# State-space decays from split running sums in one matmul, the mask as a second, exponentials read from the banks

### What does this kernel compute?

```python
def step(state, inp):
    xk, dtk, bk, ck = inp
    acum = jnp.cumsum(dtk * a, axis=1)
    seg = acum[:, :, None] - acum[:, None, :]
    decay = jnp.exp(jnp.where(causal[None, :, :, None, None], seg, -jnp.inf))
    cb = jnp.einsum('btgn,bsgn->btsg', cf, bf)
    xdt = xf * dtk[..., None]
    y_diag = jnp.einsum('btsgr,bsgrp->btgrp', cb[..., None] * decay, xdt)
    y_off = jnp.einsum('btgn,bgrpn->btgrp', cf, state) * jnp.exp(acum)[..., None]
    ...
```

### What does the change do?

Once, before the rounds, the running sums of all heads are transposed (three transposes), and split into a rounded high part and a remainder that lie on different partitions of one operand (`decay_of`, in `zeros`, and `decay_mov`). Per group, ScalarE scales `decay_of` by a column that keeps the group's partitions, into `decay_stat`. One fp32r matmul of 512 columns, `decay_stat` with `decay_mov`, then gives the differences of the sums of all four heads of a block. For the two diagonal blocks a matmul of `after` (-2^100 above the diagonal) with the identity adds the mask in the same bank. ScalarE takes the exponentials straight from banks 4 and 3. The third block uses bank 4 again, after the first exponential. C·B moves to bank 5 and is multiplied unmasked. The subtractions and the masked copy `CBm` on VectorE go.

```diff
--- before.py
+++ after.py
@@ -29,6 +29,7 @@
 F32R = mybir.dt.float32r
 I32 = mybir.dt.int32
 AXX = mybir.AxisListType.X
+AXXY = mybir.AxisListType.XY
 
 P = 128
 T = 256
@@ -126,6 +127,9 @@
 
         _, hT, hT_hi, hT_lo = phase(w_hi_dense=((SPLIT, SLOT), F32R), hT=((KD, T), F32), hT_hi=((KD, T), F32R),
                                     hT_lo=((KD, T), F32R))
+        _, decay_mov, decay_stat, after, ident_r = phase(
+            w_hi_again=((SPLIT, SLOT), F32R), decay_mov=((TT, REP, P), F32R), decay_stat=((2, 3, P), F32R),
+            after=((P,), F32R), ident_r=((P,), F32R))
         w_hi = sb("w_hi", [P, HI, SLOT], F32R)
         slot_loaded = [sem(f"slot_loaded{r}") for r in range(RING)]
         hi_ready = sem("hi_ready")
@@ -200,9 +204,9 @@
         f_hT_hi, f_hT_lo = phase(f_hT_hi=((KF, T), F32R), f_hT_lo=((KF, T), F32R))
         f_sg, f_hh = xs[:, 0].rearrange("p (t n) -> p t n", t=TT), xs[:, 1].rearrange("p (t n) -> p t n", t=TT)
 
-        z, y, acc, Xdt, arg, M, CBm, sq_out, U = phase(
+        z, y, acc, Xdt, arg, M, sq_out, U = phase(
             z=((G, TT, 256), F32), y=((G, TT, 256), F32), acc=((4, T), F32),
-            Xdt=((TT, REP * 64), F32), arg=((3, REP, P), F32), M=((3, REP, P), F32), CBm=((3, P), F32),
+            Xdt=((TT, REP * 64), F32), arg=((3, REP, P), F32), M=((3, REP, P), F32),
             sq_out=((TT, 256), F32), U=((4, T + 3), F32))
 
         XC = xs[:].rearrange("p t (a b) -> p (t a b)", b=T).rearrange("p (s a b) -> p s a b", s=2, b=T)
@@ -215,6 +219,11 @@
             m_sg=((2, 512), F32), m_hh=((2, 512), F32), m_hT_hi=((KF, P), F32R), m_hT_lo=((KF, P), F32R),
             xgT_hi=((KD, P), F32R), xgT_lo=((KD, P), F32R), xg=((D,), F32), yg=((D,), F32),
             gain_row=((D,), F32), cmp8=((2, TT, E * E), F32))
+        part_masks = sm[:].rearrange("p a b c -> p (a b c)")
+        top, bot, not_bot, upper, lower = (part_masks[:, i:i + 1] for i in range(5))
+        of_head, of_group = part_masks[:, 8:8 + REP], part_masks[:, 16:16 + G]
+        decay_of = zeros[:, 0:3 * P].rearrange("p (b s) -> p b s", b=3)
+
         bank = [ctx.enter_context(nc.psum_tensor(f"bank{i}", [P, 512], F32)) for i in range(8)]
         FIRST_AT = [(2, 0), (2, 1), (3, 0), (3, 1), (4, 0), (4, 1), (5, 0), (6, 0)]
         first_rows = [bank[b][:, P * a:P * (a + 1)] for b, a in FIRST_AT]
@@ -259,8 +268,10 @@
             sem, ("f_gate", "f_up", "f_silu", "f_h", "f_T", "f_Tsb"))
         c_dt, c_nabs, c_e, c_u1, c_ln, c_ea, c_dtA, c_acol, c_z, c_zs = map(
             sem, ("c_dt", "c_nabs", "c_e", "c_u1", "c_ln", "c_ea", "c_dtA", "c_acol", "c_z", "c_zs"))
-        c_proj, c_u, c_pad, c_conv, c_xc, c_xT, c_cb, c_abc, c_xd, c_arg, c_exp, c_m, c_y, c_yadd = map(
-            sem, ("c_proj", "c_u", "c_pad", "c_conv", "c_xc", "c_xT", "c_cb", "c_abc", "c_xd", "c_arg",
+        c_sums, c_sumsT, c_parts, c_stat, c_abx, c_exp0 = map(
+            sem, ("c_sums", "c_sumsT", "c_parts", "c_stat", "c_abx", "c_exp0"))
+        c_proj, c_u, c_pad, c_conv, c_xc, c_xT, c_cb, c_abc, c_xd, c_exp, c_m, c_y, c_yadd = map(
+            sem, ("c_proj", "c_u", "c_pad", "c_conv", "c_xc", "c_xT", "c_cb", "c_abc", "c_xd",
                   "c_exp", "c_m", "c_y", "c_yadd"))
         c_gated, c_sq, c_var, c_sqrt, c_yT, c_yTsb = map(
             sem, ("c_gated", "c_sq", "c_var", "c_sqrt", "c_yT", "c_yTsb"))
@@ -594,12 +605,21 @@
                     ahead(SO0 + 2 * (s - G + 1))
                 g = s - 1
                 if 0 <= g < G:
-                    act.wait_ge(c_arg, g + 1)
-                    act.activation(arg[:, 0:2], arg[:, 0:2], ACT.Exp)
-                    for r in range(REP):
-                        ins = act.activation(arg[:, 2, r], bank[5][:, r * P:(r + 1) * P], ACT.Exp,
-                                             bias=acol[:, 2 * SH + g * REP + r:2 * SH + g * REP + r + 1])
-                    ins.then_inc(c_exp, 1)
+                    if g == 0:
+                        act.wait_ge(c_parts, 1)
+                        act.activation(decay_stat[:, 0], decay_of, ACT.Copy, scale=of_group[:, 0:1]).then_inc(c_stat, 1)
+                    if g >= 1:
+                        act.wait_ge(c_m, g)
+                    act.wait_ge(c_abc, g + 1)
+                    act.activation(arg[:, 0], bank[4][:].rearrange("p (r t) -> p r t", r=REP), ACT.Exp
+                                   ).then_inc(c_exp0, 1)
+                    act.activation(arg[:, 1], bank[3][:].rearrange("p (r t) -> p r t", r=REP), ACT.Exp
+                                   ).then_inc(c_exp0, 1)
+                    act.wait_ge(c_abx, g + 1)
+                    act.activation(arg[:, 2], bank[4][:].rearrange("p (r t) -> p r t", r=REP), ACT.Exp).then_inc(c_exp, 1)
+                    if g + 1 < G:
+                        act.activation(decay_stat[:, (g + 1) % 2], decay_of, ACT.Copy,
+                                       scale=of_group[:, g + 1:g + 2]).then_inc(c_stat, 1)
                 if s < G:
                     ahead(GR0 + 2 * s + 4)
                 g = s - 3
@@ -993,6 +1013,11 @@
             pe.matmul(bank[7][:, 2 * SH:3 * SH], ones[:], dtA[:, 0, :], start=True, stop=True).then_inc(c_acol, 1)
             pe.wait_ge(c_zs, 8)
 
+            pe.wait_ge(c_sums, 1)
+            for b in range(3):
+                ins = pe.transpose(bank[6][:, b * P:(b + 1) * P], M[:, 0, b], ident[:])
+            ins.then_inc(c_sumsT, 1)
+
             def y_transposes(g):
                 pe.wait_ge(c_gated, g + 1)
                 if g >= 1:
@@ -1049,26 +1074,29 @@
 
                     if g >= 1:
                         pe.wait_ge(c_exp, g)
+                    pe.wait_ge(c_stat, g + 1)
                     for t in range(TT):
-                        for r in range(REP):
-                            ins = pe.matmul(bank[4 + t][:, r * P:(r + 1) * P],
-                                            dtA[:, t, g * REP + r:g * REP + r + 1].to_broadcast([P, P]), tri[:],
-                                            start=True, stop=True)
+                        pe.matmul(bank[4 - t][:], after, ident_r.unsqueeze(1).to_broadcast([P, REP, P]),
+                                  start=True, stop=False)
+                        ins = pe.matmul(bank[4 - t][:], decay_stat[:, g % 2, t], decay_mov[:, t], start=False, stop=True)
                     ins.then_inc(c_abc, 1)
                     pe.wait_ge(c_xc, 4 * (g + 1))
                     if g >= 1:
-                        pe.wait_ge(c_xd, 2 * g)
+                        pe.wait_ge(c_xd, g)
                     for t in range(TT):
                         for i in range(2):
                             ins = pe.transpose(bank[2][:, t * T + i * P:t * T + (i + 1) * P],
                                                XC[:, g % 2, i, t * P:(t + 1) * P], ident[:])
                     ins.then_inc(c_xT, 1)
                     B_, C_ = XC[:, g % 2, 2], XC[:, g % 2, 3]
-                    pe.matmul(bank[3][:, 0:T], B_[:, 0:P], C_, start=True, stop=True)
-                    pe.matmul(bank[3][:, T:T + P], B_[:, P:T], C_[:, P:T], start=True,
+                    pe.matmul(bank[5][:, 0:T], B_[:, 0:P], C_, start=True, stop=True)
+                    pe.matmul(bank[5][:, T:T + P], B_[:, P:T], C_[:, P:T], start=True,
                               stop=True).then_inc(c_cb, 1)
+                    pe.wait_ge(c_exp0, 2 * g + 1)
+                    pe.matmul(bank[4][:], decay_stat[:, g % 2, 2], decay_mov[:, 1], start=True, stop=True).then_inc(c_abx, 1)
                 if s == G:
-                    pe.wait_ge(c_xd, 2 * G)
+                    pe.wait_ge(c_xd, G)
+                    pe.wait_ge(c_exp0, 2 * G)
                     for c in range(3):
                         out_product(c, (1,))
             for c in (3, 4):
@@ -1447,6 +1475,16 @@
             ahead(FGU0 + 2)
             inverse(st[:, 1], sqrt_done, 2, inv_ready)
 
+            dve.tensor_reduce(top, ident[:, 0:64], AXX, ALU.add)
+            dve.tensor_reduce(bot, ident[:, 64:P], AXX, ALU.add)
+            quarters = ident[:].rearrange("p (a b c) -> p a b c", a=2, b=2)
+            dve.tensor_reduce(upper, quarters[:, :, 0, :], AXXY, ALU.add)
+            dve.tensor_reduce(lower, quarters[:, :, 1, :], AXXY, ALU.add)
+            dve.tensor_reduce(of_head, ident[:].rearrange("p (j r) -> p r j", r=REP), AXX, ALU.add)
+            dve.tensor_reduce(of_group, ident[:].rearrange("p (q g i) -> p g q i", q=4, g=G), AXXY, ALU.add)
+            dve.drain()
+            dve.tensor_scalar(not_bot, bot, -1.0, None, ALU.mult)
+
             def f_lo(j):
                 for b in range(TT):
                     dve.wait_ge(f_This, 2 * j + b + 1)
@@ -1517,8 +1555,36 @@
 
             dve.tensor_copy(acol[:, 0:2 * SH], bank[7][:, 0:2 * SH])
             dve.drain()
-            dve.tensor_tensor(acol[:, 2 * SH:3 * SH], bank[7][:, 2 * SH:3 * SH], acol[:, 0:SH], ALU.subtract)
-            dve.drain()
```

(53 more changed lines are left out.)

### Where does the old version spend its time?

How to read it: one execution, slowest core, us unless ns; L and a number is a source line. 1 busy time by engine, 2 the same in 40 slices (tenths; PEclk the granted TensorE clock), 3 DMA queues, 4 the chain that set the end, 5 groups by cost and what they waited for, 6 DMA issues and landing times.

```text
span 1610.5 us, 21532 instructions
## 1 busy us (share of the span) xinstructions
PE 1546.4 (96%) x7787; PEld 1306.2 (81%) x7787; DVE 1231.5 (76%) x1066; ACT 1021.3 (63%) x941; POOL 70.5 (4%) x97
## 2 busy tenths in 40 slices
PE   7799999989999989999999999999999999999997
PEld 6678888868899977878888888888888888888885
DVE  4655555444498855888898898898898898898996
ACT  5355444344466734777777777777877777776774
POOL 2006000000000000400000000000000000000020
PEclk9799999999999979999999999999999999999999
DMA  8239955535533322999999999999999999999997
GB/s 311 80 105 382 353 192 177 189 131 169 145 113 105 104 100 103 350 389 366 400 382 377 395 372 378 384 379 371 387 383 366 395 385 375 374 387 384 418 382 294
DMA packets 166232, 476.25 MB, mean 296 GB/s; under 512 B 9152, under 2 KB 35024, under 8 KB 166176
## 3 DMA queue, kind: packets, MB, share of 16 engines
q1 hardware_dynamic: 157152, 446.73, 74.5%
q0 software_dynamic: 5888, 19.23, 3.1%
q10 hardware_dynamic: 3136, 9.54, 1.5%
HBM read 454.49 MB, written 20.97 MB: 295 GB/s over the span
## 4 chain that ended last, share of the span: by engine, by line
PE 86%; DVE 7%; ACT 2%; DMA 2%; issue 1%; DVEq 1%; SPq 0%; ACTq 0%
PE bank L731 27%; PE bank L733 27%; PE bank L732 26%; DVE w_lo L1258 2%; DVE acc L1529 1%; PE bank L1141 1%; DMA ring<-swa_w_qkv_in 1%; DMA ring<-moe_w_gu_in 1%; ACT w_hi L432 1%; DVE arg L1553 1%; PE bank L1054 1%; DVE w_lo L1599 0%; PE bank L839 0%; PE bank L1128 0%; PE bank L941 0%
## 5 line engine op out<-in xcount | busy, mean ns | idle before, releaser
L1599 DVE TENSOR_TENSOR w_lo<-ring,w_hi 128x2048 fp32r<-128x2048 f32 x336 | 763.8, 2290 | 82.8 <-PE bank L733 73.4
L627 ACT ACTIVATE w_hi<-ring 128x2048 fp32r<-128x2048 f32 x336 | 634.9, 1919 | 147.5 <-DMA ring<-moe_w_gu_in 90.9
L731 PE MATMUL bank<-w_hi,xgT_hi 128*128 128x512 f32 x896 | 351.7, 392 | 4.1 <-DVE w_lo L1599 3.1
L733 PE MATMUL bank<-w_hi,xgT_lo 128*128 128x512 f32 x896 | 349.5, 390 | 0.0
L732 PE MATMUL bank<-w_lo,xgT_hi 128*128 128x512 f32 x896 | 349.1, 390 | 0.0
L1258 DVE TENSOR_TENSOR w_lo<-ring,w_hi 128x2048 fp32r<-128x2048 f32 (+1 forms) x84 | 190.1, 2265 | 137.2 <-ACT w_hi L432 136.8
L432 ACT ACTIVATE w_hi<-ring 128x2048 fp32r<-128x2048 f32 (+1 forms) x84 | 159.0, 1898 | 133.1 <-PE bank L733 125.5
L731 PEld LDWEIGHTS bank<-w_hi,xgT_hi 128*128 128x128 f32 x896 | 168.6, 188 | 38.9 <-DVE w_lo L1599 3.5
L733 PEld LDWEIGHTS bank<-w_hi,xgT_lo 128*128 128x128 f32 x896 | 168.5, 188 | 35.3
L732 PEld LDWEIGHTS bank<-w_lo,xgT_hi 128*128 128x128 f32 x896 | 168.7, 188 | 34.3
L731 PE MATMUL bank<-w_hi,m_hT_hi 128*128 128x512 f32 x448 | 175.8, 392 | 0.0
(11 more groups left out here) (304 smaller groups left out, 1718.0 us busy)
## 6 DMA issues: line engine op xcount, KB each, us to landing
ring<-moe_w_gu_in SPq DMA_DIRECT2D x230, 1024.0 KB, 7.0
ring<-moe_w_down_in SPq DMA_DIRECT2D x112, 1024.0 KB, 7.0
ring<-ffn_w_gu_in SPq DMA_DIRECT2D x28, 1024.0 KB, 6.1
ring<-ffn_w_down_in SPq DMA_DIRECT2D x14, 1024.0 KB, 4.8
xg_rows<-zeros POOLq DMA_DIRECT2D x36, 256.0 KB, 12.7
ring<-ssm_w_in_in SPq DMA_DIRECT2D x8, 1024.0 KB, 4.9
ring<-ssm_w_in_in SPq DMA_DIRECT2D x16, 512.0 KB, 3.7
ring<-ssm_w_in_in SPq DMA_DIRECT2D x32, 256.0 KB, 4.2
```

Source lines behind the costliest of these rows:

```text
L627: act.activation(w_hi[:, c % HI], ring[:, c % RING], ACT.Copy).then_inc(hi_ready, 1)
L731: pe.matmul(o, stat[0], mov[0], start=start, stop=False)
L733: return pe.matmul(o, stat[1], mov[0], start=False, stop=stop)
L1599: dve.tensor_tensor(w_lo[:, c % SPLIT], ring[:, c % RING], w_hi[:, c % HI].bitcast(F32), ALU.subtract).then_inc(lo_ready, 1)
```

### How fast was the old version?

| what | value |
|---|---|
| median of 3 runs | 1610.5 us (1609.83 to 1616.07) |
| the profiled execution: its own time, its span | 1612.23 us, 1610.5 us |
| TensorE matmuls busy, of the span | 96% |
| VectorE, ScalarE busy | 76%, 63% |
| mean granted TensorE clock | 0.974 |
| first decay matmul (L1054), of group 0, starts | 438.5 us |
| projection of group 7 ends | 552.5 us |
| from 480 to 560 us: TensorE idle before L1002, waiting for `yT_lo` (VectorE) | 4.7 us |
| subtractions of one group (L1553) on VectorE | 2.15 us |
| masking of C·B of one group (L1571, L1572) on VectorE | 0.48 + 0.28 us |

### Faster or slower?

Run time went up by 2.1%.

| | before | after |
|---|---|---|
| median, runs taken together | 1613.28 us (1609.83 to 1616.82, 4 runs) | 1645.79 us (1643.75 to 1651.24, 4 runs) |
| ratio to before | | 1.0209, 95% interval 1.0187 to 1.0231 |
| profiled execution: own time, span | 1612.23 us, 1610.5 us | 1645.07 us, 1643.0 us |

The account below looks back on a forecast made before the run. The prediction took a loop from projection through convolution, SiLUs and exponential to the fifth product to set the rounds. Six rounds +38, last round +2, set-up +3, tail -3: +40, 1650 us; it predicted 1648 us, range 1628 to 1662.

Parts of the forecast that it names:

- the loop closes: Group rounds: fifth product waits through projection, convolution, SiLUs, exponential; next projection 10.8 us after the last ended, TensorE idle about 5.5 us.
- The half clock: After each idle stretch, some 6 us of each projection would run at clock 0.50, 3 us more: rounds of 25.3 us.
- Six rounds: Six group rounds, 19.0 us each before, would each take 6.3 us more: +38 us.
- The set-up: Set-up of the split sums and the late first weights: +3 us.
- The tail: After the rounds: a shorter tail, since the last M comes sooner, -3 us.
- last round: The last group round, counted apart from the six: +2 us.
- The other side: Group rounds: exponential early enough, about three VectorE waits of 2.8 us and 3.6 us of half clock go; 1592 us; faster 0.07.

### Why was the prediction right, and where its sizes were off?

The kernel went from 1613.3 to 1645.8 us; 1648 was predicted. **The main cause is one new wait in TensorE's program.** The fifth product of a group (the third block of the decays, the one below the diagonal) reuses bank 4, so it waits for ScalarE's first exponential. In ScalarE's order that comes after the SiLUs, which need the convolution, which needs the projection that TensorE has just ended; and the next projection stands behind the product. With that wait alone added to the kernel before, and none of the new arithmetic, the kernel took 1639.3 us (ratio 1.0167), with rounds of 23.9 to 24.3 us. With the product moved behind half of the next projection in the changed kernel, it took 1612.4 (ratio 0.9986), rounds of 16.5 to 17.5.

**That the loop closes.** The forecast followed it link by link: convolution 5.16 us, SiLUs 1.71, table load, exponential, next projection 10.8 us after the last. It held: in the round looked at the convolution began at 499.31 and the next projection at 508.76, 9.45 us later (the forecast had 513.65 to 522.9, 9.25); that was 11.0 us after the last projection ended, and TensorE was idle for 5.1 of the 5.5 us foreseen. The profile of the kernel before held each duration; what the diff added was only the edge that joined them.

The Trainium skill, "ScalarE: Activation LUTs", section "What ACT_TABLE_LOAD costs", gives about 1283 ns for the load, plus a drain of about 1380 ns. The trace agrees with the first and shows nothing of the second: the SiLUs end at 506.21, the load runs from 506.23 for 1.28 us, the exponential starts at 507.52. With the drain the loop would be some 1.4 us longer in each round, by an estimate from that page.

**The half clock: right in kind, too large.** It was put at some 6 us of each projection, 3 us lost per round. The projection's first 21 products started every 0.21 us, from 508.76 to 513.2, instead of every 0.12: 4.4 us at clock 0.50, which lost 1.9. The 11.0 us between projections, 11.5 of projection at full clock and these 1.9 are 24.4 us; from group 3 on the rounds took 24.0 to 24.5, where 25.3 was forecast. The Trainium skill, "TensorE: Matmul & The Clock Gate", section "HAM oscillation — how this bites in real kernels", describes this shape: a wait in each turn of a loop makes each turn start at the low clock. The trace agrees; it shows 0.50 from 508 to 512 us, after the idle stretch that began at about 503.

**Six rounds: +38 forecast, +33.2 measured** (147.0 us against 113.8). Besides the clock, the first of them took 25.4 us, since TensorE waited 8.9 us there for the first group's weights. With these made earlier it took 23.8, so some 1.6 us that the forecast counted with the set-up are in these 33.2.

**The set-up was mis-sized: +3 forecast, +8.8 measured up to the end of the round of group 0.** The forecast gave its 3 us for the split of the sums and the late first weights no working. The split does not run ahead of the rounds: its nine small operations, 4.7 us together, stand in VectorE's program behind the convolution of group 0 and ahead of the low weight part that the next projection needs. VectorE, then TensorE, in the changed kernel:

```profile
435.58 1.23 DVE L1584 TENSOR_TENSOR decay_mov<-M,sm 128x1024 fp32r<-128x1024 f32 x1
436.73 4.49 DVE L1286 TENSOR_TENSOR w_lo<-ring,w_hi 128x2048 fp32r<-128x2048 f32 x2
```

```profile
439.07 0.58 PE L751 MATMUL bank<-hT_hi,w_hi 128*128 128x256 f32 x1 [6.12 <-DVE w_lo L1286]
```

In the kernel before, that low part started at 430.47; here it starts at 436.73, and TensorE waits 6.12 us instead of 1.39; after the wait the granted clock was 0.50 (440 to 444 us), which by an estimate makes up most of the rest. The round of group 0 took 22.1 us instead of 14.8. Another 1.5 us came before it, 1.3 of them TensorE's wait for the sums that it transposes. With the split placed behind the low part (and the first group's weights made earlier) that round took 14.8 us, and the kernel 1633.7.

**The tail: +2 and -3 forecast, -9.1 measured.** The forecast counted only the earlier last M. But two waits of TensorE went that the kernel before has near the end of the stage, 4.6 us for `yT_lo` and 3.1 us for `CBm`. With the wait alone in the kernel before, VectorE's work unchanged, the tail shortened by 6.1 us: the wait for `yT_lo` was gone, and where the wait for `CBm` had been TensorE still stood idle for 3.1 us. So the slower rounds themselves account for 6.1 of the 9.1, since VectorE catches up in them. The other 3.0 have the size of the wait for `CBm`; at that place the changed kernel waits 0.6 us. That its lighter work on VectorE is what removed this wait is argued, not tested alone.

So the total was right partly by luck, because the misses cancel: rounds 5 too high, set-up 6 too low, last round and tail 8 too high. The sum was +40 us, the figure given (1648) was +37.5 over the 1610.5 that it started from, and the change cost 32.5. That 1648 and 1645.8 lie as near as 2.2 us owes 2.8 us to the kernel before, whose median is 1613.3 with its four runs taken together.

**The other side.** The forecast named a rival: VectorE's relief removes the waits of every second round, three of 2.8 us, for 1592 us. The three waits were 2.8, 1.9 and 4.6 us, the last of them in the tail. The gain exists, but only without the loop: with the exponentials ahead of the SiLUs and the split sums behind the low part, the changed kernel took 1594.9 us, ratio 0.9898. The waits for `yT_lo` fell from 9.4 us to 0.8 and the rounds took about 18 us. The gain in the rounds does not hang on ScalarE's new order: with that order left alone and the fifth product behind half a projection, they took 16.5 to 17.5 us, against 19.0 on average before. The new order was not tried in the kernel before. How the gain divides between VectorE and TensorE is not shown. By an estimate from the timelines, TensorE's decay products went from 1.84 us a group (515.15 to 516.99) to 1.0 (500.78 to 501.79) plus 0.2 for the fifth, some 5 us in eight groups.

### What carries over to other kernels?

A buffer used again within one round ties the engine that fills it to the one that empties it, at the place where each stands in its own program. Follow that edge through each engine's order until it comes back: if it passes through the work that the waiting engine has just handed out (here projection, convolution, SiLU), it closes a loop, and where the loop is longer than any engine's own work, as here, it sets the round. Moving one product of 0.2 us (start to start at full clock) behind half a projection, or the exponentials ahead of the SiLUs, was worth 33 to 40 us of 1646. One-off work is priced by what stands behind it in its engine's order, not by its own length.

### What did the runs show of the hardware?

The clock added to what each wait cost. With waits of 5.1 us after the change, and of 3.9 us in the kernel before with the wait alone, the projection that followed started at clock 0.50 (1.2 GHz) in the rounds looked at, and both kernels have rounds of 24 us; with waits of about 1 us (exponentials first) the round looked at stayed at 1.00 (2.4 GHz). In the kernel before, shorter idle stretches did it too: after 2.83 us (until 491.29) and after 1.91 us (until 531.66) the projection ran at 0.50 for some us. Over the stretch from 437 to 600 us the granted clock was 0.91 before, 0.84 after, and 0.97 with the exponentials first. One window after the stretch of 1.91 us, then the long windows in that order:

```profile
536.00:538.00 2.00, 2.00 (x10) 2.00 (x11) 2.00 (x5) 0.41 (x1) 0.00 (x0) 0.50 0.00 0
```

```profile
437.00:600.00 163.00, 150.21 (x1077) 144.52 (x1076) 130.97 (x254) 102.85 (x180) 0.00 (x0) 0.91 0.33 105
```

```profile
437.00:600.00 163.00, 125.78 (x878) 121.54 (x878) 94.01 (x156) 88.22 (x141) 0.00 (x0) 0.84 0.29 91
```

```profile
437.00:600.00 163.00, 149.45 (x1059) 140.04 (x1060) 118.84 (x190) 110.80 (x177) 0.00 (x0) 0.97 0.38 123
```
